# Projections of the differential queries and keys in half units between the steps of the grouped-query attention

## The edit

The order of the projections is keys and values, grouped queries, then the differential values, and last the differential queries and keys. The last three are done in units of one row tile by 256 columns, and each unit in two halves of four contraction blocks (12 matmuls). The 12 value units (24 halves) stand ahead of the attention; there the grouped queries are rotated and turned as well. The 24 units of differential queries and keys (48 halves) stand one half after each head's scores in the 24 steps of the grouped-query attention. A unit's result is copied by ScalarE, multiplied by the sines on VectorE, by the cosines and added on GpSimd, turned by TensorE and copied by ScalarE. For the units' banks the grouped attention keeps one set of score banks instead of two, with scores one step ahead, one output bank instead of two, and one bank in which the grouped output and the units are turned. The turned grouped output is first copied to the place of the used queries; its high part is made by ScalarE and its low part by GpSimd, 768 columns at a time, in the differential pairs. The loops of both attentions are unrolled. Weight chunks are four blocks of 256 columns for the units, still 1024 wide. In the cut diff the functions of GpSimd, ScalarE, VectorE and TensorE follow in this order.

```diff
--- before.py
+++ after.py
...
-PROJ = [(512, 256, 4, 2), (0, 512, 2, 8), (768, 512, 2, 8), (1280, 512, 2, 8), (1792, 512, 2, 0)]
-G_KV, G_Q, G_DQ, G_DK, G_DV = range(5)
...
+PROJ = [(512, 256, 4, 2), (0, 512, 2, 8)]
+G_KV, G_Q = range(2)
+FIRST_BLOCK = [8, 0]
...
+UNIT = 256
+SETS = [("v", 1792, 0), ("v", 1792, 1), ("q", 768, 0), ("k", 1280, 0), ("q", 768, 1), ("k", 1280, 1)]
+UNITS = len(SETS) * T
+VALUE_UNITS = 2 * T
+BLOCK0 = {"q": 4, "k": 10}
+SET_CHUNK = sum(KT // k for _, _, k, _ in PROJ)
+HEAD_START = 2 * VALUE_UNITS
+
+
+def half_of(m):
+
+    return 2 * (m // 4) + m % 2, m % 4 // 2
+
+
+def finished(m):
+
+    return half_of(m)[0] if m % 4 >= 2 else None
+
+
+def turned(m):
+
+    n = 2 * (m // 4) - 2 + m % 4
+    return n if m % 4 < 2 and n >= VALUE_UNITS else None
+
+
+def set_done(m):
+
+    nxt = SET_CHUNK + 2 * (m // (2 * T) + 1)
+    if nxt >= SET_CHUNK + 2 * len(SETS):
+        return None
+    return {2 * T - 3: nxt, 2 * T - 1: nxt + 1}.get(m % (2 * T))
+
...
+        def unit_out(n):
+
+            b = 6 if n < VALUE_UNITS and n // 2 % 2 == 0 else 2
+            return bank[:, b + n % 2, 0:UNIT]
+
+        def score_bank(e, h):
+
+            return h if e <= STEPS else 2 * (e % T % 2) + h
+
+        grouped_out = bank[:, 6, 0:P]
+        turned_out = bank[:, 7, 0:2 * P]
 
...
+
+            def unit_rotate(l, n):
+
+                e = n - VALUE_UNITS
+                src, sin, cos = unit_src[n % 2], unit_sin[n % 2], unit_cos[n % 2]
+                table = rope[:, 0, seq_of(n % T)[2], :]
+                pool.wait_ge(unit_copied.sem, unit_copied.at(l, e))
+                pool.tensor_tensor(cos.rearrange("p (h d) -> p h d", d=HD), src.rearrange("p (h d) -> p h d", d=HD),
+                                   spread(table, 1, UNIT // HD), ALU.mult).then_inc(unit_cosines.sem, 1)
+                pool.wait_ge(unit_cosines.sem, unit_cosines.at(l, e))
+                pool.wait_ge(unit_sines.sem, unit_sines.at(l, e))
+                pool.tensor_tensor(src, cos, sin, ALU.add).then_inc(unit_rotated.sem, 1)
+
+            def grouped_low(l, p):
+
+                pool.wait_ge(grouped_hi.sem, grouped_hi.at(l, p))
+                pool.tensor_tensor(hT_lo[:, p, :], qkT[:, p, :], hT_hi[:, p, :].bitcast(F32),
+                                   ALU.subtract).then_inc(grouped_lo.sem, 1)
...
+                for p in range(4):
+                    q, k = p + 1, (8 + (p + 1) // 2 if p < 3 else 10)
+                    for part in range(2):
+                        unit_rotate(l, VALUE_UNITS + T * p + 2 * part)
+                        unit_rotate(l, VALUE_UNITS + T * p + 2 * part + 1)
+                        split_low(l, p + 1, part, 0, q)
+                        split_low(l, p + 1, part, 1, k)
+                    unit_rotate(l, VALUE_UNITS + T * p + 4)
+                    unit_rotate(l, VALUE_UNITS + T * p + 5)
+                for p in range(4, PAIRS):
                     for t in range(T):
                         head_rms(l, p, t)
-                        if t in (0, 2):
+                        if p < PAIRS - 1 and t in (0, 2):
                             split_low(l, p + 1, t // 2, 0, p + 1)
                             split_low(l, p + 1, t // 2, 1, p + 7)
-                for t in range(T):
-                    head_rms(l, 7, t)
+                        if t == 4:
+                            grouped_low(l, p - 4)
...
+
+            def unit_copy(l, n):
+
+                act.wait_ge(unit_done.sem, unit_done.at(l, n))
+                if n >= VALUE_UNITS + 2:
+                    act.wait_ge(turned_tr.sem, turned_tr.at(l, TURNS["unit", n - 2]))
+                else:
+                    act.wait_ge(v2_done.sem, v2_done.at(l, T + n - 2))
+                act.activation(unit_src[n % 2], unit_out(n), ACT.Copy).then_inc(unit_copied.sem, 1)
...
+
+            def fill(l, m):
+
+                n = finished(m)
+                if n is not None and n < VALUE_UNITS:
+                    unit_values(l, n)
+                elif n is not None:
+                    unit_copy(l, n)
+                if m % 4 < 2 and 4 <= m < HEAD_START + 4:
+                    unit_second_part(l, 2 * (m // 4) - 2 + m % 4)
+                if turned(m) is not None:
+                    unit_turned(l, turned(m))
+                if set_done(m) is not None:
+                    high_at(l, set_done(m))
 
             def head_squares(l, g, t):
...
+
+            def grouped_high(l, p):
+
+                act.wait_ge(turned_done.sem, turned_done.at(l, len(TURNS) - 1))
+                act.activation(hT_hi[:, p, :], qkT[:, p, :], ACT.Copy).then_inc(grouped_hi.sem, 1)
...
-                mixT_high(l, p, 1, True)
+            def gqa_step(l, e):
+
+                p, t = divmod(e, T)
+                for h in range(2):
+                    probT_high(l, e, t, h, h, P_SCALE)
+                    exp(l, e + 1, (t + 1) % T, h)
+                    fill(l, HEAD_START + 2 * e + h)
+                if mixed_at(e):
+                    grouped_mix(l, *mixed_at(e))
+                if t in (2, 4):
+                    split_high(t // 2 - 1, q_hi, p + 1)
+                    split_high(t // 2 - 1, k_hi, 8 + (p + 1) // 2 if p < 3 else 10)
 
...
+
+            def unit_rest(l, n):
+
+                dve.wait_ge(v0_done.sem, v0_done.at(l, T + n))
+                if n >= 2:
+                    dve.wait_ge(v2_done.sem, v2_done.at(l, T + n - 2))
+                dve.tensor_tensor(unit_src[n % 2], unit_out(n), v[0][:, n % T, unit_cols(n)],
+                                  ALU.subtract).then_inc(v_rest.sem, 1)
+
+            def unit_third_part(l, n):
+
+                dve.wait_ge(v1_done.sem, v1_done.at(l, T + n))
+                dve.tensor_tensor(v[2][:, n % T, unit_cols(n)], unit_src[n % 2], v[1][:, n % T, unit_cols(n)],
+                                  ALU.subtract).then_inc(v2_done.sem, 1)
+
+            def unit_sine(l, n):
+
+                e = n - VALUE_UNITS
+                dve.wait_ge(unit_copied.sem, unit_copied.at(l, e))
                 if e >= 2:
-                    dve.wait_ge(v2_done.sem, v2_done.at(l, e - 2))
-                dve.tensor_tensor(rest, src, v[0][:, t, cols], ALU.subtract).then_inc(v_rest.sem, 1)
...
+
+            def fill(l, m):
+
+                n = finished(m)
+                if n is not None and n < VALUE_UNITS:
+                    unit_rest(l, n)
+                elif n is not None:
+                    unit_sine(l, n)
+                if m % 4 < 2 and 4 <= m < HEAD_START + 4:
+                    unit_third_part(l, 2 * (m // 4) - 2 + m % 4)
+                if set_done(m) is not None:
+                    low(l, set_done(m), set_done(m))
 
...
-                mixT_low(l, p, 1, True)
+            def gqa_step(l, e):
+
+                t = e % T
+                probT_low(l, e, t, 0, 0, P_SCALE)
+                row_max(l, e + 1, (t + 1) % T, 0)
+                fill(l, HEAD_START + 2 * e)
+                if e:
+                    take_product(l, e - 1, (t - 1) % T)
+                inverse_sums(l, e, t)
+                probT_low(l, e, t, 1, 1, P_SCALE)
+                row_max(l, e + 1, (t + 1) % T, 1)
+                fill(l, HEAD_START + 2 * e + 1)
...
+                        head_scale(l, G_Q, t - 1)
+                low(l, 7, 7)
+                head_sums(l, G_Q, T - 1)
+                head_scale(l, G_Q, T - 2)
+                head_scale(l, G_Q, T - 1)
+
+                for m in range(HEAD_START):
+                    fill(l, m)
+                    if m % 2 and m < 2 * T:
+                        rotate(l, G_Q, m // 2)
+                    if m == 22:
+                        for h in range(2):
+                            row_max(l, 0, 0, h)
+                for e in range(STEPS):
+                    gqa_step(l, e)
+                for h in range(2):
+                    row_max(l, STEPS + 1, 1, h)
...
+
+            def fill(l, m):
+
+                n, half = half_of(m)
+                i, t = divmod(n, T)
+                ch = SET_CHUNK + 2 * i + half
+                if t < 2 and m % 2 == 0:
+                    pe.wait_ge(w_lo_done.sem, w_lo_done.at(l, ch))
+                if half == 0:
+                    if n < 2:
+                        pe.wait_ge(qkT_done.sem, qkT_done.at(l, T - 2 + n))
+                    elif n < 4:
+                        pe.wait_ge(scaled.sem, scaled.at(l, T + n))
+                    elif n < VALUE_UNITS:
+                        pe.wait_ge(v_rest.sem, v_rest.at(l, T + n - 4))
+                    elif n < VALUE_UNITS + 2:
+                        pe.wait_ge(v_rest.sem, v_rest.at(l, T + n - 2))
+                    else:
+                        pe.wait_ge(unit_copied.sem, unit_copied.at(l, n - 2 - VALUE_UNITS))
+                hi, lo = chunk(ch, 4)
+                rows = slice(t * P, (t + 1) * P)
+                for kk in range(4):
+                    k = 4 * half + kk
+                    out, begin, end = unit_out(n), k == 0, k == KT - 1
```

(129 more changed lines are left out.)

417 lines of the change are left out of this document (185 added, 232 removed).

## The computation

```python
h = rms_norm(x, attn_norm, NORM_EPS)
proj = h @ w_in                                   # 1024 -> 2304 columns
q_g, k_g, v_g, q_d, k_d, v_d = jnp.split(proj, SPLITS, axis=-1)   # 512, 128, 128, 512, 512, 512
...
q_g, k_g = axial(rms_norm(q_g, ...)), axial(rms_norm(k_g, ...))
o_g = gqa_attention(q_g, k_g, v_g)                # 8 heads on 2 key heads
...
q_d, k_d = apply_rope(q_d, t_c, t_s), apply_rope(k_d, t_c, t_s)
p = softmax(s1) - lam * softmax(s2)               # 4 differential heads
o_d = rms_norm(p @ v_d, diff_sub_norm, DIFF_NORM_EPS) * (1.0 - lambda_init)
x = x + jnp.concatenate([o_g, o_d], axis=-1) @ w_out
x = x + (silu(gate) * up) @ w_down                # after a second norm
```

## Where the time went without the edit

| what | value |
|---|---|
| time, median of three | 1960.04 us (1958.4 to 1963.09) |
| profiled execution, own time | 1962.26 us |
| its span | 1960.1 us |
| TensorE matmul, busy | 1822.9 us (93%) |
| VectorE, busy | 1190.7 us (61%) |
| ScalarE, busy | 824.6 us (42%) |
| GpSimd, busy | 458.6 us (23%) |
| chain of work that ended last, TensorE's share | 80% |

### One profiled run, no edit

The page is one execution under the profiler, slowest core; times in us unless marked ns, Lnnn a source line. Parts: engine busy times, 40 slices in busy tenths (PEclk is TensorE's granted clock), DMA queues, the critical chain, the costliest instruction groups (busy, mean ns, idle before and its releaser), DMA issues.

```text
span 1960.1 us, 30279 instructions
## 1 busy us (share of the span) xinstructions
PE 1822.9 (93%) x11280; PEld 1590.7 (81%) x11280; DVE 1190.7 (61%) x1875; ACT 824.6 (42%) x1811; POOL 458.6 (23%) x471
## 2 busy tenths in 40 slices
PE   5999997797999999999999999878969999999998
PEld 5887765686898989999888877656769999999896
DVE  4646777546665756566555467774556666656574
ACT  4234777524342424243333357773343433333342
POOL 2201123204231322223012012231332232322220
PEclk9999999999999999999999999999999999999999
DMA  4221000120222213121121200002112312122222
GB/s 159 58 62 43 1 1 0 28 80 27 71 70 60 87 44 108 44 86 44 65 65 55 65 23 0 1 0 65 44 34 78 94 43 87 43 87 65 65 65 86
DMA packets 121884, 107.86 MB, mean 55 GB/s; under 512 B 3472, under 2 KB 95760, under 8 KB 121776
## 3 DMA queue, kind: packets, MB, share of 16 engines
q1 hardware_dynamic: 120096, 100.74, 17.4%
q0 software_dynamic: 960, 3.28, 0.5%
q10 hardware_dynamic: 720, 2.36, 0.3%
HBM read 103.22 MB, written 3.15 MB: 54 GB/s over the span
## 4 chain that ended last, share of the span: by engine, by line
PE 80%; DVE 7%; ACT 6%; issue 4%; POOL 2%; DMA 1%; ACTq 0%; DVEq 0%; SPq 0%; POOLq 0%
PE bank L1595 14%; PE bank L1597 13%; PE bank L1596 13%; PE bank L1904 11%; PE bank L1908 11%; PE bank L1906 11%; PE bank L1680 4%; ACT stage L885 2%; PE bank L1671 2%; PE bank L1833 1%; POOL hrstd L572 1%; DMA x<-in_x_prompt_dram 1%; DVE stage L1298 1%; DVE stage L1291 1%; PE bank L1666 1%
## 5 line engine op out<-in xcount | busy, mean ns | idle before, releaser
L1595 PE MATMUL bank<-w_hi,hT_hi 128*128 128x512 f32 (+1 forms) x624 | 240.4, 385 | 3.7 <-DVE hT_lo L1310 3.1
L1597 PE MATMUL bank<-w_hi,hT_lo 128*128 128x512 f32 (+1 forms) x624 | 234.5, 376 | 0.0
L1596 PE MATMUL bank<-w_lo,hT_hi 128*128 128x512 f32 (+1 forms) x624 | 234.1, 375 | 0.0
L1168 DVE TENSOR_TENSOR x<-x,bank 128x512 f32<-128x512 f32 x120 | 82.2, 688 | 133.0 <-PE bank L1597 132.3
L1680 PEld LDWEIGHTS bank<-v,stage 128*128 128x128 f16 x2400 | 111.9, 102 | 53.3 <-issue 44.6
L1680 PE MATMUL bank<-v,stage 128*128 (+1 forms) x2400 | 128.8, 209 | 22.9 <-DVE stage L1298 12.9
L1595 PEld LDWEIGHTS bank<-w_hi,hT_hi 128*128 128x128 f32 x624 | 118.7, 190 | 25.0 <-DVE hT_lo L1310 3.8
L1597 PEld LDWEIGHTS bank<-w_hi,hT_lo 128*128 128x128 f32 x624 | 118.5, 190 | 21.5
L1077 DVE TENSOR_TENSOR w_lo<-w_raw,w_hi 128x1024 fp32r<-128x1024 f32 x44 | 53.8, 1223 | 133.9 <-ACT w_hi L692 133.9
L1596 PEld LDWEIGHTS bank<-w_lo,hT_hi 128*128 128x128 f32 x624 | 118.8, 190 | 18.9
L1101 DVE TENSOR_TENSOR w_lo<-w_raw,w_hi 128x512 fp32r<-128x512 f32 x122 | 111.0, 922 | 34.3 <-ACT w_hi L720 32.2
(11 more groups left out here) (201 smaller groups left out, 4958.3 us busy)
## 6 DMA issues: line engine op xcount, KB each, us to landing
x_raw<-in_w_gate_up_dram SPq DMA_DIRECT2D x44, 512.0 KB, 5.1
w_raw<-in_w_gate_up_dram SPq DMA_DIRECT2D x44, 512.0 KB, 4.0
w_raw<-in_w_in_dram SPq DMA_DIRECT2D x36, 512.0 KB, 3.7
w_raw<-in_w_down_dram SPq DMA_DIRECT2D x36, 512.0 KB, 3.8
w_raw<-in_w_out_dram SPq DMA_DIRECT2D x16, 512.0 KB, 3.8
x_raw<-in_w_down_dram SPq DMA_DIRECT2D x8, 512.0 KB, 4.2
out_dram<-stage SPq DMA_DIRECT2D x6, 512.0 KB, 2.6
gain<-in_gains_dram POOLq DMA_DIRECT2D x5, 512.0 KB, 4.6
```

What stands on the lines that cost most here:

```text
L1168: dve.tensor_tensor(xs, xs, bank[:, DOWN_BANK[t], :], ALU.add).then_inc(x_added.sem, 1)
L1595: pe.matmul(out, a_hi, b_hi, start=first, stop=False)
L1596: pe.matmul(out, a_hi, b_lo, start=False, stop=False)
L1597: return pe.matmul(out, a_lo, b_hi, start=False, stop=last)
```

## Timing with the edit

The kernel now needs 1.7% more time.

| | before | after |
|---|---|---|
| time, median of four | 1961.37 us (1958.4 to 1963.09) | 1994.42 us (1993.65 to 1997.24) |
| ratio | | 1.0169, 95% interval 1.0145 to 1.0194 |
| span of the profiled execution | 1960.1 us | 1991.8 us |
| TensorE matmul, busy | 1822.9 us | 1854.7 us |

The change made the kernel slower by 1.7%, some 33 us; 1965 us had been predicted, in a range that ended at 1990 us.

A forecast was written before the change was run, and what follows sets the result against it. TensorE was taken as the bound ahead of the grouped-query attention and nearly so inside it; -18 us idle time, +11.5 narrow products, +5 VectorE stall and +6 GpSimd gave +4.5 us, so 1965 us was predicted, range 1940 to 1990.

The forecast's parts named there:

- the prediction's own sum: Whole kernel: -18 us idle time, +11.5 narrow products, +5 VectorE stall, +6 GpSimd low part, together +4.5 us.
- The attention's idle time can be filled, worth 9 us a layer.: Grouped attention on TensorE: 5.6 us a layer of idle time plus 3.3 us at its start, 18 us in all.
- The change keeps the matmul work and spreads it: TensorE: matmul work stays the same, so only idle time, and perhaps a little low clock at the start, can be saved.
- Products of 256 columns cost 11.5 us.: Projections: 432 products a layer of 512 columns become 864 of 256, adding 5.8 us a layer, 11.5 us in all.
- VectorE stalls the value units, 2.5 us a layer.: First twelve half units: VectorE's rotations, value operations and weight subtractions stall TensorE 2.5 us a layer, 5 us in all.
- GpSimd's low part is exposed by a third, 6 us of 17.: Differential pairs: eight 768-wide operations ahead of the last row's norm, 2.1 us each, 17 us, a third exposed, 6 us.
- The strongest way to the other side, 1945 us: Unrolled loops and filled steps remove idle time and low clock, VectorE and GpSimd additions stay hidden: 1945 us; faster 0.36.

## Looking back

### Why the prediction was wrong

**The main cause.** The change puts 12 matmuls of 128 contraction rows between the scores of two heads, which have 64 rows each and run side by side only as neighbours: six scores of 512 columns took 0.90 us where they were neighbours, and three took 0.90 us where they were not. With the scores of each step's two heads made neighbours again, and the rest of the change kept, the kernel took 1944.73 us, 0.9917 of the kernel before (0.989 to 0.9944), against 1.0169 for the change as it was made: 49 us hang on this order alone. In the first layer the steps of the grouped attention fell from 164.4 to 141.2 us, and 18.8 of these 23.3 us are the overlap, by start distances. That is more than the change took away, since the kernel before had neighbours in only two of six row tiles of a grouped pair. The part that the change took away was not measured by itself: an estimate is 8 pairs of scores a layer at 0.9 us, 14 us in all of the 33 us lost. Setting just those apart in the kernel before cost 1.6% (1.0 to 2.2%), with a lower clock in it. By stage, 18.6 of the 31.7 us between the two profiled executions lie ahead of the differential pairs, although 15 us of idle time went away there, and 11.1 us lie in the pairs.

**The second cause** lies in the differential pairs. GpSimd's 768-wide low part (1.82 us) ran ahead of the last row's norm, for which TensorE waits to turn the output, and ScalarE's last copies of the steps' turned tiles stood behind exponentials. With both moved, the kernel took 1.0077 of the time before instead of 1.0169: 18 us. With GpSimd's move alone 9 us came back; with ScalarE's alone the time (1.0162) is not told from that of the change.

With these numbers the prediction's own sum comes close to the 33 us: -15 us of idle time, 9 for narrow columns, 5 for VectorE's stall, 18 in the differential pairs and 14 for the lost neighbours make 31 us (24 us with the 11 us that the two profiled executions show in the pairs). This sum is an estimate, since its terms come from different kernels and the 14 us are not measured.

Point by point:

- *The attention's idle time can be filled, worth 9 us a layer.* Right as far as it went: TensorE's idle time in that stretch fell from 7.8 us of 93 to 0.3 us of 166, and the clock was full; that is 7.5 us a layer instead of 9. The Trainium skill, "TensorE: Matmul & The Clock Gate", section "Part 3: Packing small matmuls — row/col tiling", says that matmuls in different row groups run at the same time, and that matmuls keep their program order. The trace agrees with the first by the 0.90 us for six scores, and the kernel with the neighbours restored shows what the second means here: with 12 matmuls of 128 rows between them, the scores of two heads took 0.90 us for each head, and as neighbours 0.90 us for both.
- *The change keeps the matmul work and spreads it, so the sum needs idle time, columns, a stall and a GpSimd operation.* This is the step that failed. The work was counted in columns and the wait in idle time, and neither shows an overlap between two matmuls. The term that was missing is the overlap of neighbouring scores, put at nothing without a reason: an estimated 14 us of what the change took away, and 49 us between the change and the same change with the scores as neighbours.
- *Products of 256 columns cost 11.5 us.* Right: made narrow in the kernel before, with nothing else changed, they cost 9.4 us (4.7 to 13.9).
- *VectorE stalls the value units, 2.5 us a layer.* About right: TensorE waited 2.4 us for the low parts of weights in the first layer, in two waits, and in the stretch into which the longer one fell (85 to 90 us) the mean granted clock was 0.72.
- *GpSimd's low part is exposed by a third, 6 us of 17.* The mechanism was right and the size too small: moved behind the norm, it gave back 9 us (1.0169 to 1.0123), and the gap between the last two norms shrank by 1.4 us in the pair that was read, of an operation of 1.82 us.
- *The strongest way to the other side, 1945 us, when idle time goes and the additions stay hidden.* A kernel met that time, 1944.73 us, but by chance and for another reason: it is the change with the scores as neighbours. The idle time went in the changed kernel too, and it took 1994 us.

Left open: what the ends of the runs of 12 matmuls cost (the run that joined two half units made a new wait of its own, 6.6 us in the first layer's steps, and came out 0.7% slower than the change), what else the new order of the steps gave beside the overlap (4.5 us in the first layer), and what the copies' move is worth alone (1.0162, not told from 1.0169). The changes with the scores as neighbours and with the moves in the pairs were not run together.

### What to carry to other kernels

Before work is put into a gap, look at what stands on both sides of it: two matmuls of 64 rows in different halves of the partitions can be one piece of work (here six took 0.90 us, as three did alone), seen in the timeline as a count of two at the same start, and filling between them costs a whole matmul's time. A busy share near 100% (here 165.72 of 166 us) doesn't say that the array is full; compare the start distances of the same group in both traces. And an operation that is moved to a less busy engine is priced by what stands behind it in that engine's order, not by the engine's share: here an operation of 1.82 us put off the norm behind it by 1.4 us.

### What the runs showed that was not expected

- With all projections ahead of the attention, and so with the steps unfilled, the first layer's steps took 126 us against 93 before, and 0.78 of the clock was granted. Of 11 us of idle time, 10.6 us in 13 waits went by until VectorE had taken the product before out of the one output bank.
- With a few scores set apart in the kernel before, the clock stayed at its lower level (0.50, which is 1.2 GHz) for 27 us, though TensorE was recorded as busy for 26.99 of them; before that it had waited 3.0 us for an exponential. In the kernel before, the same wait of 3.0 us stands there, and the clock was low in part of the same place only, 0.66 over 190 to 200 us. Why it stayed low the longer with the scores apart is not shown.
